# Gate products of a hybrid diffusion layer as three products of rounded parts and rests, with weights in chunks and modulation rows in micro pieces

## The chip, the cores and the metric

One of the eight cores of a Trainium2 chip runs the whole kernel. It has TensorE (PE; its weight loads are a row of their own, PEld), VectorE (DVE), ScalarE (ACT), GpSimd (POOL) and a queue engine SP that issues DMAs. The metric is the device time of one execution in microseconds (us). The kernel before took 2959.66 us as the median of three runs (2944.14 to 2967.16).

## The reference

The reference is one inference step of two trunk layers over 128 context tokens and 512 latent tokens, 640 rows of width 1024. In each layer the input is normalised and modulated (`h`), multiplied by `w_in`, and feeds four branches: a spatial gate, a depthwise convolution of 31 taps, a two-way RWKV scan and a windowed attention. The four results are projected, gated and summed. What the change touches:

```python
h = rmsnorm(x, lp['norm1_g']) * (1 + mod[:, 1, None]) + mod[:, 0, None]
...
proj = jnp.einsum('blnw,nwd->blnd', branches, lp['w_branch'])
gates = jax.nn.sigmoid(h @ lp['w_gate'] + lp['b_gate']).reshape(B, L, N_BRANCH, D_MODEL)
out = jnp.einsum('blnd,blnd->bld', gates, proj) @ lp['w_out']
...
x = x + mod[:, 2, None] * mix
h = rmsnorm(x, lp['norm2_g']) * (1 + mod[:, 4, None]) + mod[:, 3, None]
```

`mod` are six rows of 1024 for each of two token groups, the product of silu(c) and a weight matrix of 1024 x 6144. After the mixing comes a mixture of 16 experts, which the change does not touch. All is float32.

## The kernel before

Each engine has its own program, written out by hand; semaphores tie them. A hardware loop runs the body twice, once per layer. One layer goes through these stages (us of layer 2 in the profiled execution): modulation rows and `h` (from 1447), `z = h @ w_in` (to 1677), gMLP (to 1700), convolution (to 1758), attention (to 1893), scan in five steps (to 2366), norm of the scan (to 2396), projection and mixing, `w_out`, router, experts (to 2905).

The gates (`h @ w_gate`, 64 pieces of 128 columns by 320 tokens, each a sum of 8 products) and the last 8 of the 12 modulation slots (products of a 2-column stationary operand with 512 moving columns) are not a stage of their own. They are cut into **parts** (`PARTS`, 152 of them), and TensorE runs a few parts wherever it would wait for other engines: `behind(lo, hi)` (L847) in TensorE's program, `behind_out` (L1332) in ScalarE's, which copies or applies the sigmoid and lets SP store the gate piece in DRAM. The constants of L71 say how many parts lie in which stage: 4 before the spatial gate, 22 under the convolution, 4 under its norm, 5 under each of five attention blocks, 19 in each of five scan steps. A part is half of a gate piece or half of a slot's rows (4 products), or a slot's columns. Gates are plain float32 products of `h` and a weight slot of 2 MB in `ring`. `w_in`, `w_out` and the experts already go as three products of fp32r operands: rounded weights with rounded rows, weights' rest with rounded rows, rounded weights with the rows' rest. ScalarE rounds the weights, VectorE makes the rest.

A scan step (`for s, blocks in enumerate(STEPS)`) is a chain over all engines: low-rank products (`wa_mm`), sigmoids, decay sums, exponentials, four transposes, small 64x64 products (`n_mm`), gram products of `bT` (banks 0 to 3) and then of `kT` (banks 4 to 7), which VectorE masks into `gb` and `gk`, then six levels, each with products X, a ScalarE copy, products Y and YT and two VectorE subtractions, then the tail. GpSimd makes the level masks `nl`. TensorE waits for both masks (`gb_done`, `gk_done`) before it goes on with parts and the levels. In each of the first five levels one part lies behind X and one behind YT.

GpSimd (L695 on) clears the paddings when `z` is done, stores two small outputs, waits for them (`cache_out`), and then issues four DMAs that fill the 13 MB of `expert_rows` in DRAM with zeros (L722).

## Time and profile before

| what | value |
|---|---|
| median of three runs | 2959.66 us (2944.14 to 2967.16) |
| the profiled execution | 2948.96 us, span 2947.2 us |
| mean granted TensorE clock | 0.923 of full speed |
| PE / PEld / DVE / ACT / POOL busy | 84% / 62% / 45% / 32% / 5% |
| chain that ended last | PE 24%, DVE 4%, issue 4%, ACT 2%, DMA 2% |

The busy share of TensorE is high nearly everywhere, but it is modelled from pipelined instructions, so intervals between starts, not durations, are the price of a product. A float32 product shows as two instructions (1024 gate products, 2048 rows), an fp32r product as one. Rows of the timeline merge equal neighbours ("x32"); the mark in brackets is the idle time before and what ended it.

### The profile page before, as it was taken

How to read it: one execution, taken by the hardware profiler on the slowest of the kernel's cores; microseconds unless marked ns; L12 is line 12 of the kernel's file. 1: busy time of each engine (PE TensorE's matmuls, PEld its weight loads, DVE VectorE, ACT ScalarE, POOL GpSimd, SP SyncE). 2: the span in 40 equal slices, each digit the busy share in tenths (PEclk: the TensorE clock that was granted, in tenths of full speed). 3: DMA queues.
4: the chain of work that ended last, by engine and by line, in shares of the span. 5: the costliest groups of instructions: out<-in, count | busy, mean ns of one | idle time of the engine just before them, and what ended most of it. 6: DMA issues, size and time to landing. Idle time of an engine off the chain costs nothing. (4 is left out here: it accounts for less than half of the span.)

```text
span 2947.2 us, 40917 instructions
## 1 busy us (share of the span) xinstructions
PE 2482.7 (84%) x16436; PEld 1838.4 (62%) x16436; DVE 1338.5 (45%) x1680; ACT 940.1 (32%) x1272; POOL 147.0 (5%) x147
## 2 busy tenths in 40 slices
PE   5998889899987984989669998989899979859991
PEld 2785566676665574777348755666667646747770
DVE  2226433332333743788442383323332255448783
ACT  3122332221121122777331313312222111337772
POOL 0000000000000002000100000001000000010001
PEclk8999999999998996999879998999999989879995
DMA  7117211120212504999732362102110144079996
GB/s 303 57 70 281 93 46 71 71 74 15 74 59 100 205 39 168 383 395 397 276 141 86 143 231 73 67 23 73 72 72 25 53 169 168 29 266 398 381 371 242
DMA packets 77279, 461.33 MB, mean 157 GB/s; under 512 B 8832, under 2 KB 25216, under 8 KB 46592
## 3 DMA queue, kind: packets, MB, share of 16 engines
q1 hardware_dynamic: 57888, 347.10, 30.9%
q0 software_dynamic: 9264, 75.91, 6.9%
q10 hardware_dynamic: 9936, 35.66, 3.0%
q8 instruction: 134, 2.20, 0.3%
q14 instruction: 57, 0.47, 0.0%
HBM read 389.95 MB, written 94.90 MB: 165 GB/s over the span
## 5 line engine op out<-in xcount | busy, mean ns | idle before, releaser
L784 PE MATMUL ps<-h,ring 128*128 128x320 f32 x2048 | 623.9, 456 | 24.8 <-ACT mod_cols L1329 12.8
L784 PEld LDWEIGHTS ps<-h,ring 128*128 128x128 f32 x2048 | 393.3, 198 | 194.8 <-issue 35.9
L784 PE MATMUL ps<-arena 64*64 64x64 f32 (+3 forms) x6608 | 388.2, 248 | 48.3 <-DVE arena L1822 14.3
L784 PEld LDWEIGHTS ps<-arena 64*64 64x64 f32 (+2 forms) x6608 | 296.5, 144 | 169.4 <-issue 134.8
L2053 DVE TENSOR_TENSOR we_lo<-arena,we_hi 128x2048 fp32r<-128x2048 f32 x150 | 339.3, 2290 | 94.1 <-ACT we_hi L1492 94.1
L787 PE MATMUL ps<-fix,arena 128*128 128x128 f32 x836 | 135.2, 307 | 177.9 <-DMA arena<-expert_rows 65.5
L1492 ACT CAST we_hi<-arena 128x2048 fp32r<-128x2048 f32 x150 | 283.2, 1911 | 3.7 <-DMA arena<-in_experts 3.3
L787 PEld LDWEIGHTS ps<-fix,arena 128*128 128x128 f32 x836 | 109.4, 158 | 205.2 <-DMA arena<-expert_rows 65.7
L784 PE MATMUL ps<-ring,small 128*2 128x512 f32 x384 | 178.9, 622 | 35.2 <-DMA ring<-in_stream 21.5
L784 PE MATMUL ps<-wz_hi,hz_hi 128*128 128x512 f32 (+1 forms) x480 | 181.1, 377 | 17.9 <-DVE h L1586 17.9
L1844 DVE TENSOR_TENSOR arena<-arena,ps 128x512 f32<-128x512 f32 x50 | 34.4, 687 | 355.5 <-PE ps L784 355.5
L784 PE MATMUL ps<-wz_hi,hz_lo 128*128 128x512 f32 (+1 forms) x480 | 181.0, 377 | 0.0
L784 PE MATMUL ps<-w_lo,hz_hi 128*128 128x512 f32 (+1 forms) x480 | 180.0, 375 | 0.0
L784 PE MATMUL ps<-we_hi,te_hi 128*128 128x512 f32 x400 | 159.3, 398 | 8.8 <-DVE te_lo L2058 8.8
L784 PE MATMUL ps<-we_lo,te_hi 128*128 128x512 f32 x400 | 158.5, 396 | 0.0
L784 PE MATMUL ps<-we_hi,te_lo 128*128 128x512 f32 x400 | 158.4, 396 | 0.0
L1344 ACT ACTIVATE arena<-ps,cols 128x320 f32<-128x320 f32 x128 | 66.8, 526 | 263.2 <-PE ps L784 191.2
L784 PEld LDWEIGHTS ps<-ring,small 128*2 128x2 f32 x384 | 31.8, 87 | 167.7 <-issue 129.9
L1441 ACT COPY arena<-ps 128x512 f32<-128x512 f32 x60 | 35.1, 586 | 295.3 <-PE ps L784 295.3
L1602 DVE TENSOR_TENSOR w_lo<-ring,wz_hi 128x2048 fp32r<-128x2048 f32 x24 | 55.0, 2292 | 140.7 <-ACT wz_hi L1312 140.7
L784 PEld LDWEIGHTS ps<-wz_hi,hz_hi 128*128 128x128 f32 x480 | 91.6, 191 | 35.0 <-issue 18.4
L735 POOL TENSOR_TENSOR arena<-arena,scan_masks 128x512 f32<-128x512 f32 x50 | 73.4, 1483 | 699.7 <-ACT arena L1436 534.6
(289 smaller groups left out, 3387.9 us busy)
## 6 DMA issues: line engine op xcount, KB each, us to landing
arena<-in_experts SPq DMA_DIRECT2D x150, 1024.0 KB, 8.9
ring<-in_stream SPq DMA_DIRECT2D x58, 2048.0 KB, 7.7
arena<-expert_rows SPq DMA_DIRECT2D x50, 512.0 KB, 7.2
expert_out<-rows ACTq DMA_DIRECT2D x50, 512.0 KB, 8.3
gates<-arena SPq DMA_DIRECT2D x128, 160.0 KB, 1.8
ring<-gates SPq DMA_DIRECT2D x16, 1280.0 KB, 5.4
x_kept<-x ACTq DMA_DIRECT2D x15, 512.0 KB, 12.4
arena<-in_wbranch POOLq DMA_DIRECT2D x2, 3584.0 KB, 12.1
```

Source lines behind the costliest of these rows:

```text
L735: nc.gpsimd.tensor_tensor(nl[lev % NLS].rearrange("p (d h) t -> p d h t", d=2), nb.rearrange("p (d h) t -> p d h t", d=2), over(masks, 2, ...
L784: return nc.tensor.matmul(out, lhsT, rhs, start=start, stop=stop)
L787: return nc.tensor.transpose(out, in_, ident)
L1344: A(stage[:, i % STAGES], bank(bk, HALF), ACT.Sigmoid, bias=col("bgate")[:, n * KT + f:n * KT + f + 1]).then_inc(sig_done, 2)
L1441: nc.scalar.copy(Xc.rearrange("p g t -> p (g t)"), bank(0)).then_inc(xm_done, 1)
L1492: nc.scalar.copy(we_hi[n % HIS], raw[n % RAW]).then_inc(piece_hi, 1)
L1602: V.tensor_tensor(half_in(w_lo, v), half_in(ring, v), wz_hi[v % 2].bitcast(F32), ALU.subtract).then_inc(wlo_done, 1)
L1844: V.tensor_tensor(Tc, Tc, by_problem[2], ALU.subtract).then_inc(tc_done, 1)
L2053: V.tensor_tensor(we_lo[n % RAW], raw[n % RAW], we_hi[n % HIS].bitcast(F32), ALU.subtract).then_inc(piece_split, 1)
```

## The change

The gate pieces become 24 products each: rounded weights and rests with rounded rows `hz_hi`, and rounded weights with the rows' rest, which three DMAs move from the x tile to places that stay free (`rests`, `rests_apart`, `rests_last`) once `z` is done. Weights come in 32 chunks of 512 KB (two gate pieces each) in two buffers; ScalarE rounds a chunk (`round_chunk`), GpSimd makes the rest of the first 16 of a layer, VectorE that of the other 16 (`rests_behind`). The 8 modulation slots become 64 micro pieces of 64 columns, one ahead of each gate piece, loaded one by one into a single buffer; they, and the first four slots too, now use a stationary operand padded to 32 columns, and the eight k-products go to four strips of 32 partitions. All fits in 128 parts, half a gate piece each: 26 under the convolution instead of 22, 13 per scan step instead of 19, one per level. The gram masks are made bank by bank: the second half of the `kT` gram comes after level 1, into the same banks as the first. GpSimd's level masks use two buffers instead of three.

```diff
-GMLP_PARTS, CONV_PARTS, LN_PARTS, ATT_PARTS, STEP_PARTS = 4, 22, 4, 5, 19
+GMLP_PARTS, CONV_PARTS, LN_PARTS, ATT_PARTS, STEP_PARTS = 4, 26, 4, 5, 13
...
+PARTS = [(i, part) for i in range(UNITS) for part in range(2)]
...
+POOL_CHUNKS = (units(closed(SCAN_AT)) - 1) // 2 + 2
...
+                for i, to in enumerate(rests):
+                    n = to.shape[1]
+                    sp.dma_start(to.bitcast(F32), hz_lo_t[:, rests_from[i]:rests_from[i] + n].bitcast(F32)).then_inc(rests_moved, 16)
+                load_micro(0)
+                for i in range(UNITS):
+                    if i < UNITS - 1:
+                        sp.wait_ge(mod_mm, now.value("mod_mm", SLOTS_MOD + i + 1))
+                        load_micro(i + 1)
+                    if i % 2 and i // 2 + 2 < CHUNKS:
+                        sp.wait_ge(gate_mm, now.value("gate_mm", 2 * (i + 1)))
+                        load_chunk(i // 2 + 2)
+                    sp.wait_ge(sig_done, now.next("sig_done", 2))
...
+                pool.wait_ge(rests_moved, now.value("rests_moved", 48))
                 pool.sem_inc(waits_settled, 1)
                 for f in range(FT):
...
+                pool.wait_ge(keys_ready, now.next("keys_ready"))
+                for q in range(POOL_CHUNKS):
+                    pool.wait_ge(whi_done, now.value("whi_done", 2 * SLOTS_IN + q + 1))
+                    nc.gpsimd.tensor_tensor(wg_lo[q % 2], wg[q % 2], wg_hi[q % 2].bitcast(F32), ALU.subtract).then_inc(pool_split, 1)
...
+                for i, part in PARTS[lo:hi]:
+                    q, n, at = i // 2, i % 8 // 2, i % 2 * HALF
                     if part == 0:
...
+                        if i >= 2:
+                            pe.wait_ge(sig_done, now.value("sig_done", 2 * (i - 1)))
+                        if i >= 3 and i % 2:
+                            micro_columns(q - 1, 6 + i % 2)
+                        micro_rows(i)
+                        if i == 0:
+                            pe.wait_ge(rests_moved, now.value("rests_moved", 48))
+                        if i % 2 == 0:
+                            name, value = now.gate_split(q)
+                            pe.wait_ge(pool_split if name == "pool_split" else wlo_done, value)
+                    hi_w, lo_w = [t[q % 2].rearrange("p (k c) -> p k c", k=KT) for t in (wg_hi, wg_lo)]
+                    out = bank(6 + i % 2, HALF)
+                    for k in range(4 * part, 4 * part + 4):
+                        mm(out, hi_w[:, k], hz_hi[:, k, at:at + HALF], k == 0, False)
+                        mm(out, lo_w[:, k], hz_hi[:, k, at:at + HALF], False, False)
+                        ins = mm(out, hi_w[:, k], h_lo(k, at), False, k == KT - 1)
...
-                    pe.wait_ge(gb_done, now.next("gb_done"))
-                    pe.wait_ge(gk_done, now.next("gk_done"))
-                    behind(closed(part + 6), part + 8)
+                    gram(0, bT, 0)
+                    gram(1024, bT, 1).then_inc(gram_mm, 1)
+                    pe.wait_ge(tc_done, now.value("tc_done", s * (INNER + 1) + 1))
+                    pe.wait_ge(nc_done, now.next("nc_done"))
+                    gram(2048, kT, 0).then_inc(gram_mm, 1)
+                    behind(closed(part + 6), part + LEVELS_FROM)
...
+                    nc.scalar.copy(micro_row[q % 2][:, at:at + MICRO], bank(bk)[:, HALF:HALF + MICRO]).then_inc(mod_rows, 1)
+                    if i >= 3 and i % 2:
+                        micro_column_out(q - 1, bk)
...
+                    if i % 2 == 0 and 2 <= i // 2 + 1 < CHUNKS:
+                        round_chunk(i // 2 + 1)
```

TensorE from the end of `z` to the spatial gate's products (those of `arena,cols` that wait for `vn_done`). Before:

```order
L784 MATMUL ps<-wz_hi_53,hz_lo 128x128
L858 REGISTER_ALU [waits z_dve,z_act]
L784 MATMUL ps<-ring,small 2x512 [waits slot0_loaded]
L784 MATMUL ps<-ring,small 2x512 x7
L784 MATMUL ps<-h,ring 128x320 [waits slot1_loaded]
L784 MATMUL ps<-h,ring 128x320 x7
L784 MATMUL ps<-arena,cols 128x320 [waits vn_done]
```

Of the change, up to the first four of the 48 gate products that stand ahead of the same `vn_done`:

```order
L896 ISA [waits z_dve,z_act]
L840 MATMUL ps<-arena,silu_c_padded 32x64 [waits micro_loaded]
L840 MATMUL ps<-arena,silu_c_padded 32x64 x7
L917 ISA
L920 ISA [waits rests_moved]
L840 MATMUL ps<-hz_hi,wg_hi_54 128x320 [waits pool_split]
L840 MATMUL ps<-hz_hi,wg_lo_52 128x320
L840 MATMUL ps<-rests,wg_hi_54 128x320
```

The first gate piece now waits for the moved rests and for GpSimd's split of chunk 0, where it waited for a loaded slot.

GpSimd of the change, from the end of `z` on (`z_act`, `z_dve`); the rows before differ only in that they have no `rests_moved` and no `TENSOR_TENSOR` there:

```order
L750 ISA [waits z_act,z_dve]
L754 MEMSET x 128x15 [waits rests_moved]
L757 MEMSET x 128x1536
L765 DMA out_new_k<-arena 128x128
L766 DMA out_new_v<-arena 128x128
L773 DMA expert_rows<-in_stream 64x16384 [waits cache_out]
L773 DMA expert_rows<-in_stream 64x16384 x2
L773 DMA expert_rows<-in_stream 16x8192
L777 REGISTER_ALU [waits keys_ready]
L778 TENSOR_TENSOR wg_lo_52<-ring,wg_hi_54 128x1024 [waits whi_done]
```

The split of chunk 0 stands behind the outputs' wait and the zero fill.

TensorE in a scan step, from the small products of `n_mm` to Y of level 0 (third step). Before:

```order
L784 MATMUL ps<-arena 128x256 x8
L1036 REGISTER_ALU [waits modc_done,mod_rows]
L784 MATMUL ps<-arena 128x256 [waits nc_done,tc_done]
L784 MATMUL ps<-arena 128x256 x7
L784 MATMUL ps<-fix,combT 128x2 [waits mod_rows,gk_done,gb_done]
L784 MATMUL ps<-h,ring 128x320 [waits modc_done,slot1_loaded]
L1050 REGISTER_ALU [waits tc_done]
L784 MATMUL ps<-arena 64x64 [waits nl_ready]
L784 MATMUL ps<-h,ring 128x320 x4
L784 MATMUL ps<-arena 64x64 [waits xm_done]
```

Of the change:

```order
L840 MATMUL ps<-arena 128x256 x8
L840 MATMUL ps<-arena 128x256 [waits nc_done,tc_done]
L840 MATMUL ps<-arena 128x256 x3
L1108 REGISTER_ALU [waits tc_done]
L1110 REGISTER_ALU [waits gram_done]
L840 MATMUL ps<-arena 64x64 [waits nl_ready]
L840 MATMUL ps<-arena 64x64 x15
L840 MATMUL ps<-arena,silu_c_padded 32x64 [waits micro_loaded]
L840 MATMUL ps<-hz_hi,wg_hi_55 128x320 [waits wlo_done]
L840 MATMUL ps<-arena 64x64 [waits gram_done]
```

X of level 0 now waits for one mask (`gram_done`) instead of four; the column product and the gate part ahead of it are gone.

## Rows read from the trace of the kernel before

**Rows 1.** Windows of layer 2: us, busy PE, PEld, DVE, ACT, POOL, granted clock, DMA
```profile
1700.00:1758.30 58.30, 51.93 (x168) 31.83 (x169) 52.19 (x62) 6.00 (x17) 0.00 (x0) 0.92 0.73 252
...
1892.60:2365.80 473.20, 432.91 (x4599) 314.46 (x4599) 147.85 (x258) 99.83 (x176) 37.30 (x26) 0.96 0.16 58
```

**Rows 2.** Timeline, PE: start, us, line, tiles, count; float32 parts, then fp32r pairs
```profile
1847.43 8.78 PE L784 MATMUL ps<-h,ring 128*128 128x320 f32 x32
2187.26 7.03 PE L784 MATMUL ps<-ring,small 128*2 128x512 f32 x16
...
182.20 0.39 PE L784 MATMUL ps<-wz_hi,hz_lo 128*128 128x512 f32 x1
182.42 0.39 PE L784 MATMUL ps<-wz_hi,hz_hi 128*128 128x512 f32 x1
...
219.98 0.28 PE L784 MATMUL ps<-wz_hi,hz_lo 128*128 128x128 f32 x1
220.09 0.28 PE L784 MATMUL ps<-wz_hi,hz_hi 128*128 128x128 f32 x1
```

**Rows 3.** Timeline, PE, a scan step of layer 2 from n_mm into the levels
```profile
2107.78 3.09 PE L784 MATMUL ps<-arena 64*64 64x64 f32 x80 [1.43 <-DVE arena L1822]
...
2118.72 4.08 PE L784 MATMUL ps<-h,ring 128*128 128x320 f32 x8 [0.90 <-ACT mod_cols L1329]
2122.73 1.15 PE L784 MATMUL ps<-arena 64*64 64x64 f32 x32
2123.81 2.42 PE L784 MATMUL ps<-h,ring 128*128 128x320 f32 x8
2126.16 2.08 PE L784 MATMUL ps<-arena 64*64 64x64 f32 x64
...
2130.52 1.15 PE L784 MATMUL ps<-arena 64*64 64x64 f32 x32
...
2184.55 1.99 PE L784 MATMUL ps<-arena,scan_sums 128*128 128x256 f32 x8 [0.66 <-ACT arena L1423]
```

**Rows 4.** Timeline, DVE and POOL, the masks of that step
```profile
2112.08 4.61 DVE L1629 TENSOR_TENSOR x<-ps,scan_masks 128x1024 f32<-128x1024 f32 x4
...
2109.72 4.80 POOL L735 TENSOR_TENSOR arena<-arena,scan_masks 128x512 f32<-128x512 f32 x3 [71.58 <-ACT arena L1436]
```

**Rows 5.** The page's groups on ScalarE: an expert piece rounded, a gate piece's sigmoid
```profile
L1492 ACT CAST we_hi<-arena 128x2048 fp32r<-128x2048 f32 x150 | 283.2, 1911 | 3.7 <-DMA arena<-in_experts 3.3
...
L1344 ACT ACTIVATE arena<-ps,cols 128x320 f32<-128x320 f32 x128 | 66.8, 526 | 263.2 <-PE ps L784 191.2
```

**Rows 6.** DMA issues, KB, us to landing: stretches in the zero fill, then whole page
```profile
gates<-arena SPq DMA_DIRECT2D x1, 160.0 KB, 30.9
expert_rows<-in_stream POOLq DMA_DIRECT2D x1, 512.0 KB, 43.4
...
gates<-arena SPq DMA_DIRECT2D x1, 160.0 KB, 23.1
...
ring<-in_stream SPq DMA_DIRECT2D x58, 2048.0 KB, 7.7
gates<-arena SPq DMA_DIRECT2D x128, 160.0 KB, 1.8
```

**Rows 7.** Timeline of layer 2 after z: POOL, then PE, then DVE
```profile
1677.46 0.34 POOL L703 MEMSET x<- 128x15 f32 x6 [212.63 <-DVE arena L594]
...
1686.48 2.18 POOL L722 DMA_DIRECT2D expert_rows<-in_stream  x4 [5.21 <-DMA out_new_v<-arena]
...
1690.10 2.32 PE L784 MATMUL ps<-arena,cols 128*128 128x320 f32 x8
...
1700.78 52.46 DVE L1697 SCALAR_TENSOR_TENSOR x<-x,cols 128x655 f32<-128x655 f32 x60
```

**Rows 8.** Timeline of the two layer starts: PE in layer 1, DVE in layer 2
```profile
51.63 4.70 PE L784 MATMUL ps<-fix,arena 2*128 2x2 f32 x32
...
1493.17 0.17 DVE L1571 TENSOR_SCALAR small<-small 128x5 f32<-128x5 f32 x1 [5.92 <-issue]
```

321 lines of the change are left out of this document (179 added, 142 removed).

## Prediction

> **What bounds the kernel now.** I read the windows by stage first, since the change acts in four of them: the opening after `z`, the convolution, the attention and the scan. The scan of one layer takes 473.20 us, 94.6 per step, and TensorE is busy for 432.91 of them [rows 1]: it is TensorE's program, parts included, that sets the step. The convolution stage takes 58.30 us [rows 1], and VectorE's taps fill 52.46 of them without a gap [rows 7]; TensorE's 22 parts lie under them and end a little later. Then I read the prices from the timeline. Two gate pieces (32 rows, since a float32 product shows as two) take 8.78 us with the last one's tail [rows 2], 4.3 each. One modulation slot takes 7.03 [rows 2]. In a scan step two things matter. The small products start at 2107.78 and X of level 0 starts at 2122.73, 14.95 later [rows 3]: in between TensorE waits for VectorE's four gram masks (4.61 us, [rows 4]), runs the columns and then one gate part which takes 4.08 instead of 2.15 because the array has just idled [rows 3]. And a level repeats after 7.79 (2122.73 to 2130.52): X 1.08, a part 2.35 (2123.81 to 2126.16), Y and YT 2.01, a part 2.35 [rows 3].
>
> **Price of a new gate piece.** 24 fp32r products of 320 columns. At 512 columns one starts 0.23 us after the other (182.20, 182.42; over a long run 0.228), at 128 columns 0.11 [rows 2]. 512 columns at 2.4 GHz are 0.213, so 0.015 is on top; 320 columns then cost 0.133 + 0.015 = 0.148. A straight line between both rows gives 0.170, the price of the wider product 0.228. I take 0.148, as a product that wide is paid by its columns: 3.55 us a piece against 4.3.
>
> The Trainium skill (TensorE: Matmul & The Clock Gate, LDWEIGHTS) has a weight load of 128 columns at 128 / 1.2 = 107 ns. The 0.11 of the 128-column products agrees with it, so those would be bound by the load, and a load of 107 would hide under 133 ns of columns; if it were added instead, a product would cost 0.24 and a piece 5.8. No row here has 320 columns of fp32r.
>
> **Price of a micro piece.** 8 products, 16 rows, of 64 columns, on four strips. X of a level is 32 such rows on two halves of the array in 1.08 us, 0.034 each [rows 3], so about 0.55; if the strips did not overlap, 64 x 4 columns at 2.4 GHz eight times, 0.85. Between tiles of other shape something is lost: 8 rows of a gate part take 2.35 between small products and 2.15 in a row [rows 3, 2], 0.2. So a part without a micro piece costs 2.0 in a level, with one 2.7, and a whole piece about 4.45 including its column product. 64 pieces are 285 us per layer where parts were 64 x 4.3 + 8 x 7.03 + 8 = 340.
>
> The Trainium skill (TensorEngine Tiling (Array Packing), Key Properties) says that changing the tiling mode drains the array, which speaks against 64 pieces instead of 8 slots. The 0.2 of [rows 3, 2] agrees. Two changes for each piece would be 26 us per layer at the very most; inside the levels a change is there anyway.
>
> **The opening, per layer.** `z` ends near 1677 and the spatial gate's products start at 1690.10 [rows 7]. Now the first gate piece stands ahead of them and waits for GpSimd's split of chunk 0. What stands ahead of it: the rests, 2.6 MB, with chunk 1 3.1 MB; 2 MB take 7.7 us [rows 6], so 11, to about 1688 (no row moves SBUF to SBUF; 7 to 20 us bound it). GpSimd's own path to the zero fill is 9.0 us (1677.46 to 1686.48) and 2.2 for issuing it [rows 7]: 1699. A split of 1024 columns: three of 512 took 4.80 [rows 4], so 3.2: 1702. Two pieces, the first partly at the slow clock after some 25 us of idling (+1.8, the difference seen in [rows 3]): 1712. The spatial gate starts 21 us later than before, and so does the convolution on VectorE: 1722 to 1774.
>
> **The convolution, per layer.** The zero fill of 13 MB starts 9 us after the rests, at 1697. Before, its last transfer landed 43.4 us after issue, and the small gate stores issued inside it landed after 30.9 and 23.1 us instead of 1.8 [rows 6]. Nothing on the critical path was loaded then. Now piece 2 needs a micro load issued near 1708, behind a gate store on the same queue, piece 4 a chunk issued at 1712. I let both land when the fill ends, a few us sooner than before as no 2 MB slot shares it: 1738. Then pieces 2 and 3, to 1748, and eleven more. A pair repeats not at 8.9 but at 9.6: after its first piece (4.45) ScalarE copies, takes the sigmoid (0.53) and rounds the next chunk (half of 1.91, [rows 5]), 2.0 with hand-overs, and GpSimd splits it, 3.2. 5.5 x 9.6 = 52: TensorE leaves the convolution at 1800, not at 1758: **+42**. VectorE, done at 1774, is not the bound.
>
> The Trainium skill (DMA: Bandwidth & Descriptors, Arbitration) has each engine switch between queues packet by packet. A store or micro load has 8 rows per engine, the fill 13 rows of up to 64 KB; 43.4 / 13 = 3.3 us a row, eight turns 27, near the 23 to 31 seen.
>
> **Norm and attention.** Parts there cost as much as before (25 parts: 12.5 x 4.45 = 56 against 55 with one slot and a half among them). In blocks with four parts under the softmax the next piece follows at once, while ScalarE, back from its exponentials, still has to take a sigmoid, round and wait for GpSimd: about 4 us in two blocks. **+8**.
>
> **The scan.** Third step as the pattern. (a) n_mm to X(0): the identity is added 4.3 after 2107.78, one mask is 4.61 / 4 = 1.15, X starts at 5.7 instead of 14.95: -9.2; in steps two and four a part stands there, -7.0. (b) Levels: five times 7.79 becomes 1.08 + 2.0 or 2.7 + 2.01, 5.45 on average, -11.7, plus half a gram, 0.75; in the last level the part now lies ahead of YT and VectorE's finish is bare, +1: -10; steps two and four have a part more, -8.5. (c) Ahead of n_mm the sigmoids bind (TensorE waited 0.66 for them even with two parts, [rows 3]), so one part less there gives nothing; later 10 to 11 us of parts instead of a slot and a piece and a half give -2.5. Sum: 3 x 21.7 + 2 x 18 = 101; taken as **-100** per layer. VectorE's splits (1.2 us each, about three a step) and ScalarE's roundings fall into idle time there: VectorE is busy for 147.85 of 473 [rows 1].
>
> **Norm of the scan**: four parts, 9 us, under about 17 of VectorE: nothing. **Layer starts.** In layer 1 the columns follow the rows of four slots at 51.63 [rows 8]; a slot falls from 7 to 9 us to about 2, and two of them lie on the path: **-13**. In layer 2 VectorE's 1493.17 [rows 8], the end of the experts, binds: 0.
>
> **Sum.** Per layer +42 + 8 - 100 = -50; twice, and 13: 113. 2947.2 - 113 = 2834 of span; the execution is 1.8 above its span and 0.4% below the median, so the median comes to 2847.
>
> **Rivals.** *Forecast*, 0.57: 2790 to 2900. *The scan gains half*, 0.14: ScalarE's and VectorE's new work sits in program order ahead of the masks and transposes; a rounding that waits for its piece's sigmoid holds `tildeT_act`. For it: TensorE already waits 1.43 for VectorE's copy at 2107.78 [rows 3]. Against it: the idle time above. +100: 2945. *The loads are not held up by the fill*, or GpSimd's path is shorter, 0.13: the convolution ends near 1781, -20 each: about 2805; against it 23.1 and 30.9. *Slower: a 320-column fp32r product costs what a 512-column one does*, 0.228: a piece then takes 5.5 + 0.9, 1.9 more, on about 50 exposed pieces per layer, +190: 3037. It turns into a loss once the product costs more than 113 / (2 x 50 x 24) above 0.148, that is 0.195. For it: nothing but the lack of a row; against: the 128-column row shows that width matters. 0.08. That the change doesn't do what it says (three rounded products no cheaper than one float32) is this one in a milder form: at 0.179 a piece costs 4.3 and only the idle time is won: +75: 2922. 0.08.
>
> **Numbers.** 2847. The range has to reach over the milder form and half of the lost scan: 2770 to 2945. About 1% is what a measurement of this kernel can tell from no change, that is 2930 and 2989: faster 0.79, same 0.12, slower 0.09.
>
> **What would show it.** Starts of the gate products 0.148 apart; the spatial gate near 1711 in layer 2 less the 13 us; TensorE waiting for `micro_loaded` or the split in the zero fill; a convolution stage of about 90 us; scan steps of 72 to 77 us; X of level 0 less than 8 us after n_mm. Wrong if a step stays above 85 us or the fill holds the loads beyond its end.

## Result and the profile after

The changed kernel takes 2911.15 us (median of 4 runs, 2901.87 to 2915.99), the kernel before 2958.59 (4 runs): ratio 0.9837, 95% interval 0.9813 to 0.9862. It is faster by 1.6%, or 47 us. The forecast was 2847, a gain of 113. All times here and below are medians of executions that lie within 1.5% of the fastest one of their kernel; a single execution, of 2973.7 us with the fill in the scan (section 1), does not and is left out.

Where the 113 went is read off the marks that the forecast used, in the two profiled executions (spans 2947.2 and 2898.7, so 48.5 us):

| stretch | before | after | change | forecast |
|---|---|---|---|---|
| start to the end of `z`, layer 1 | 230.3 | 226.0 | -4.3 | -13 |
| `z` to scan, layer 1 | 212.1 | 269.9 | +57.8 | +50 |
| scan, layer 1 | 480.4 | 389.0 | -91.4 | -100 |
| scan's end to `z` of layer 2 | 600.0 | 607.2 | +7.2 | 0 |
| `z` of layer 2 | 154.2 | 153.8 | -0.4 | 0 |
| `z` to scan, layer 2 | 215.6 | 266.0 | +50.4 | +50 |
| scan, layer 2 | 477.4 | 410.0 | -67.4 | -100 |
| rest | 577.2 | 576.8 | -0.4 | 0 |

What was slow in the forecast is slow: the opening and the convolution together cost what they were to cost. The scan gave back less, and most of what is missing is in one layer. The windows of layer 2 after (us, busy PE, PEld, DVE, ACT, POOL, granted clock, DMA), from the end of `z`: opening, convolution, norm with attention. They answer to [rows 1]:

```profile
1645.90:1687.71 41.81, 16.66 (x108) 14.76 (x108) 11.16 (x26) 16.16 (x21) 10.05 (x17) 0.67 0.84 293
1687.71:1768.93 81.22, 56.66 (x533) 53.80 (x533) 59.78 (x60) 14.31 (x36) 15.35 (x6) 0.85 0.56 174
1768.93:1911.91 142.98, 113.50 (x931) 105.08 (x928) 49.17 (x79) 57.12 (x120) 20.08 (x9) 0.92 0.26 78
```

And the whole scans of the kernel after, layer 1 and layer 2, each with TensorE's 5192 or 5193 products:

```profile
495.87:884.88 389.01, 363.96 (x5192) 330.66 (x5192) 171.14 (x280) 112.09 (x207) 39.63 (x26) 0.95 0.19 58
1911.91:2321.88 409.97, 386.34 (x5193) 351.86 (x5193) 171.15 (x280) 112.36 (x207) 39.62 (x26) 0.89 0.18 55
```

With the same instructions, one layer at a granted clock of 0.95 and the other at 0.89, the two are 21 us apart. VectorE, ScalarE and GpSimd are busy for the same time to 0.3 us; only TensorE's busy time grows, by 22. The kernel before had 480.4 us at 0.96 and 477.4 at 0.96. One step shows it more sharply, the fourth of each layer:

```profile
726.06:803.75 77.69, 73.39 (x1069) 67.19 (x1065) 33.87 (x56) 22.41 (x43) 8.29 (x5) 0.98 0.23 67
2157.89:2242.37 84.48, 80.85 (x1067) 74.37 (x1065) 33.86 (x56) 22.53 (x43) 8.29 (x5) 0.88 0.21 62
```

Before, this step took 95.3: 17.6 less in layer 1, for which the forecast said 18. The third step took 94.2 and takes 72.5 in layer 1 (clock 0.97), 21.7 less, exactly the forecast; in layer 2 it takes 81.0 at 0.88.

**Where in a step the clock falls.** TensorE's timeline (start, us, line, tiles, form, count) at the end of the third step, first in layer 1:

```profile
712.89 0.68 PE L840 MATMUL ps<-arena 64*64 64x64 f32 x16
714.57 1.11 PE L840 MATMUL ps<-scan_state_scaled,arena 64*128 64x64 f32 x16 [1.01 <-issue]
715.61 2.00 PE L840 MATMUL ps<-arena,x 128*128 128x64 f32 x16
717.54 1.11 PE L840 MATMUL ps<-scan_state_scaled,arena 64*128 64x64 f32 x16
718.58 2.00 PE L840 MATMUL ps<-arena,x 128*128 128x64 f32 x16
720.41 1.95 PE L840 MATMUL ps<-x,arena 128*128 128x64 f32 x16
```

and then in layer 2:

```profile
2137.90 0.68 PE L840 MATMUL ps<-arena 64*64 64x64 f32 x16
2139.59 1.11 PE L840 MATMUL ps<-scan_state_scaled,arena 64*128 64x64 f32 x16 [1.01 <-issue]
2140.62 2.15 PE L840 MATMUL ps<-arena,x 128*128 128x64 f32 x16
2142.70 1.97 PE L840 MATMUL ps<-scan_state_scaled,arena 64*128 64x64 f32 x16
2144.60 3.67 PE L840 MATMUL ps<-arena,x 128*128 128x64 f32 x16
2148.07 3.62 PE L840 MATMUL ps<-x,arena 128*128 128x64 f32 x16
```

Both begin alike. In layer 2 every group from 2142.70 on takes 1.8 times as long: 3.67 for 2.00 is the level of 1.2 GHz for that of 2.4. What TensorE did before it fell: small products, a bare wait of 1.01 us for VectorE's T, small products again. It stays low through the 15 us up to the next step's wide products (2157.89). In the kernel before, a gate part stood between the last YT products and these (it was started at 2163.76 there), covering that wait; the change put the part ahead of YT. The prediction saw that ("VectorE's finish is bare, +1") and priced the wait alone.

The windows of the whole tail of the first step, from its first product with `scan_state_scaled` to the next step's wide products, show what a dip costs, in layer 1 and in layer 2:

```profile
560.76:572.25 11.49, 10.80 (x129) 10.33 (x129) 0.00 (x0) 2.46 (x3) 0.00 (x0) 1.00 0.17 54
1976.49:1995.47 18.98, 18.29 (x129) 17.57 (x129) 0.00 (x0) 2.46 (x3) 0.00 (x0) 0.55 0.10 33
```

Three of layer 2's five tails are like this (19.0, 18.3 and 19.5 us), none of layer 1's (11.5 to 13.4). By their granted clocks, 27 of the 44 us of clock that layer 2's scan lost lie in its tails, where the kernel before lost 2 of 17.

**The opening and the zero fill.** TensorE's waits there, and the rows that end them:

```profile
1657.22 0.66 PE L840 MATMUL ps<-arena,silu_c_padded 128*32 128x64 f32 x16 [11.34 <-DMA arena<-in_mod_stream]
1666.87 0.64 PE L840 MATMUL ps<-hz_hi,wg_hi 128*128 128x320 f32 x1 [8.99 <-POOL wg_lo L778]
...
1676.55 2.32 PE L840 MATMUL ps<-arena,cols 128*128 128x320 f32 x8
...
1706.01 0.65 PE L840 MATMUL ps<-arena,silu_c_padded 128*32 128x64 f32 x16 [21.03 <-DMA arena<-in_mod_stream]
```

`z` ends at 1645.9. The spatial gate comes 30.7 us behind it (before 13.1: 1690.10 in [rows 7] less 1677.0), and the third piece's micro load is there 60.1 us behind it; the forecast had 61. What was issued inside the fill in that stretch, to landing:

```profile
ring<-in_gate_stream SPq DMA_DIRECT2D x1, 512.0 KB, 30.4
gates<-arena SPq DMA_DIRECT2D x1, 160.0 KB, 30.3
```

which is the 30.9 and 23.1 of [rows 6] again, now with TensorE waiting for a load of the same queue.

**The gate products.** Starts at the full clock, then at half of it:

```profile
1673.91 0.31 PE L840 MATMUL ps<-hz_hi,wg_hi 128*128 128x320 f32 x1
1674.06 0.31 PE L840 MATMUL ps<-hz_hi,wg_lo 128*128 128x320 f32 x1
1674.20 0.31 PE L840 MATMUL ps<-rests,wg_hi 128*128 128x320 f32 x1
...
1707.02 0.47 PE L840 MATMUL ps<-hz_hi,wg_lo 128*128 128x320 f32 x1
1707.29 0.47 PE L840 MATMUL ps<-rests,wg_hi 128*128 128x320 f32 x1
1707.56 0.47 PE L840 MATMUL ps<-hz_hi,wg_hi 128*128 128x320 f32 x1
```

1673.91 to 1676.40 are 17 steps of 0.147 us (forecast 0.148). At half the clock the step is 0.268.

### The profile page after: what moved, and what is told of

Same layout as the page of the kernel before. It is cut to its first block, busy times and chain, and to the rows that moved or that the text cites. A ratio compares the mean times of both kernels' runs of the same rounds, so it can differ in the third digit from the quotient of the medians.

```text
span 2898.7 us, 47925 instructions
## 1 busy us (share of the span) xinstructions
PE 2342.9 (81%) x19252; PEld 1988.7 (69%) x19252; DVE 1401.9 (48%) x1713; ACT 1009.0 (35%) x1448; POOL 229.6 (8%) x179
## 4 chain that ended last, share of the span: by engine, by line
PE 60%; DMA 12%; DVE 10%; issue 9%; ACT 6%; POOL 1%; SPq 1%; ACTq 0%; DVEq 0%; POOLq 0%
PE ps L840 57%; DMA arena<-in_mod_stream 4%; PE ps L843 3%; DMA arena<-in_experts 3%; ACT we_hi L1579 3%; DVE we_lo L2158 1%; DMA x_kept<-x 1%; DMA arena<-expert_out,slots 1%; POOL expert_rows L814 1%; DMA expert_out<-rows 1%; DMA rests_last<-hz_lo 1%; DVE arena L2188 1%; DVE small L1836 1%; ACT arena L1496 0%; DMA arena<-expert_rows 0%
## 5 line engine op out<-in xcount | busy, mean ns | idle before, releaser
L840 PE MATMUL ps<-arena 64*64 64x64 f32 (+3 forms) x6608 | 423.4, 251 | 31.5 <-DMA arena<-in_wbranch 12.5
L840 PEld LDWEIGHTS ps<-arena 64*64 64x64 f32 (+2 forms) x6608 | 325.9, 147 | 130.2 <-issue 110.2
L840 PE MATMUL ps<-hz_hi,wg_hi 128*128 128x320 f32 x1024 | 346.5, 338 | 18.1 <-POOL wg_lo L778 18.1
L840 PE MATMUL ps<-hz_hi,wg_lo 128*128 128x320 f32 x1024 | 327.6, 320 | 0.0
L840 PE MATMUL ps<-rests,wg_hi 128*128 128x320 f32 x768 | 248.0, 323 | 0.0
L840 PEld LDWEIGHTS ps<-hz_hi,wg_hi 128*128 128x128 f32 x1024 | 202.9, 198 | 33.2 <-POOL wg_lo L778 18.5
L840 PEld LDWEIGHTS ps<-hz_hi,wg_lo 128*128 128x128 f32 x1024 | 203.6, 199 | 0.0
L840 PEld LDWEIGHTS ps<-rests,wg_hi 128*128 128x128 f32 x768 | 154.4, 201 | 0.0
L1421 ACT COPY combT<-ps 128x64 f32<-128x64 f32 x128 | 26.9, 210 | 347.6 <-PE ps L840 347.4
L840 PE MATMUL ps<-arena,silu_c_padded 128*32 128x64 f32 x2048 | 58.6, 236 | 97.3 <-DMA arena<-in_mod_stream 97.3
```

What stands on the lines that cost most here:

```text
L840: return nc.tensor.matmul(out, lhsT, rhs, start=start, stop=stop)
L1421: nc.scalar.copy(micro_row[q % 2][:, at:at + MICRO], bank(bk)[:, HALF:HALF + MICRO]).then_inc(mod_rows, 1)
```

## The experiments

Each kernel is an edit of the changed kernel, at 2911.2 us. Ratios are to the kernel before, with their 95% intervals. A clock of 0.95 is the mean granted clock of a stretch, as the windows give it. The clock lost in a stretch is its length times one less the granted clock.

### 1. What holds the loads: the size of the fill's rows, or its place

```diff
-                    pool.dma_start(rows_dram[at:at + n], nothing[0:n]).then_inc(rows_zeroed, 16)
+                    pool.dma_start(rows_dram[at:at + n].rearrange("(a b) d -> b a d", a=64), nothing[0:n].rearrange("(a b) d -> b a d", a=64)).then_inc(rows_zeroed, 16)
```

> The changed kernel with the zero fill cut into rows of 4 KB instead of 64 KB; same bytes, same queue, same place. Theory (the fill holds the loads because every transfer of 8 rows per DMA engine takes turns with rows of 64 KB): the third micro load lands a few us after its issue instead of when the fill ends, so TensorE's wait of 21 us between the opening and the third gate piece shrinks to under 6 us in each layer, and the median falls by 25 to 40 us, from 2911 to about 2875 to 2885. Rival (the fill holds them by its bytes, 13 MB at the full rate of the engines, whatever the size of its rows): the wait stays at 15 to 21 us and the median within 10 us of 2911. A second rival: GpSimd has to write 16 times as many descriptors, its split of chunk 0 comes later and eats the gain.

Measured: 2899.4 us (2887.8 to 2906.5), ratio 0.9806 (0.9771 to 0.9841). The long wait is 2.58 us:

```profile
1696.35 0.65 PE L840 MATMUL ps<-arena,silu_c_padded 128*32 128x64 f32 x16 [2.58 <-DMA arena<-in_mod_stream]
```

but the next loads wait too (1.89, 3.62 and 2.40 us), and the stage from the first tap to the transposes is 72.2 and 72.9 us instead of 80.7 and 81.2. So the size of the rows makes the long wait; the shorter ones stay. The Trainium skill (DMA: Bandwidth & Descriptors, Arbitration) has an engine change queues after a whole packet; smaller rows shortening the wait agrees with that, and the 5 to 6 us that the stage is still longer than with the fill taken out of it (67.6 and 67.0, below) suggest that sharing the bytes costs as well. The forecast of 25 to 40 us off the median was missed: it gained 12 where 17 came back in this stage, and the intervals of the two ratios overlap. In the profiled execution both scans ran at 0.89 and took 410.0 and 410.7 us, 22 more than the changed kernel's two.

The fill at another place, behind GpSimd's last chunk split, in the first scan step:

```diff
+                pool.wait_ge(keys_ready, now.next("keys_ready"))
+                for q in range(POOL_CHUNKS):
...
                 nothing = a["stream"][DEPTH * (SLOTS - SLOTS_BEHIND - SLOTS_BACK):].rearrange("s p (r d) -> (s p r) d", d=D)
...
-                pool.wait_ge(keys_ready, now.next("keys_ready"))
-                for q in range(POOL_CHUNKS):
...
```

> The changed kernel with the zero fill issued by GpSimd after its last chunk split, at the start of the scan, and otherwise unchanged (64 KB rows). Theory (rows of 64 KB hold every micro and chunk load that is issued while they run): the wait of 21 us in the convolution goes, the split of chunk 0 is ready 2 us earlier, but one to three of the loads of the first scan step land after 20 to 30 us and TensorE waits there; the gain per layer is 21 + 2 less 10 to 30, the median between 2870 and 2920. Rival (only the convolution has loads without slack; in the scan a piece takes so long that the held loads are in time): a full 40 to 46 us off, about 2867.

Measured: 2944.5 us (2915.5 to 2958.8, 9 runs), 0.9959 (0.9926 to 0.9992). The convolution stage is 67.7 and 67.3 us, 13 to 14 shorter, and the first scan step is 98.9 in both layers (76.4 and 83.6 in the changed kernel). In layer 2's first step TensorE waited for micro loads (us in total, times, longest):

```profile
PE ps L840 <- DMA arena<-in_mod_stream: 18.7, 2, 11.7
```

The wait moved with the fill. The median lies 25 us above the range that was expected; the runs scatter over 43 us, the profiled one (2915.5) is the fastest of them, and why this kernel scatters most is open.

The fill where nothing on the path is loaded, when the branch mix is done:

```diff
                 pool.dma_start(Xt[:, :], x_kept_dram).then_inc(x_back, 16)
+                pool.wait_ge(mix_done, now.value("mix_done", 4 * KT))
+                pool.sem_inc(waits_settled, 1)
+                nothing = a["stream"][DEPTH * (SLOTS - SLOTS_BEHIND - SLOTS_BACK):].rearrange("s p (r d) -> (s p r) d", d=D)
...
```

> The changed kernel with the zero fill (64 KB rows, as it was) issued by GpSimd only when the branch mix of the layer is done, beside the output projection, where DMA is idle and no micro piece or chunk is loaded any more; nothing else. Theory (the fill alone makes the wait of 21 us in the convolution, and moving it into the first scan step only moved the wait): the wait goes, the first scan step stays near 76 to 84 us, so 15 to 20 us per layer come back and the median is about 2875 to 2882. Rival (what the loads miss in the convolution is not the fill but the single micro buffer and the queue order): the wait stays over 10 us and the median is above 2895. A second rival: the fill now delays the expert pieces or the rows sent to them: the stretch from the scan's end to the experts' end, 514.5 us, grows by 10 to 20 us and eats the gain.

Measured: 2880.2 us (2872.2 to 2900.1), 0.9752 (0.9692 to 0.9812): 31 us below the changed kernel. The third piece's micro rows follow the transposes at once,

```profile
1681.24 3.27 PE L844 MATMUL ps<-fix,arena 128*128 128x128 f32 x20 [2.10 <-DVE arena L1779]
1684.44 0.66 PE L841 MATMUL ps<-arena,silu_c_padded 128*32 128x64 f32 x16
```

the stage is 67.6 and 67.0 us, and the first rival falls: the single micro buffer was not the cause of the long wait. So does the second: from the scan's end to the experts' end it is 514.4 us in layer 1, where it was 514.5. What ends the convolution now is VectorE, for whose taps TensorE waits before it transposes their result:

```profile
1754.30 2.39 PE L844 MATMUL ps<-fix,x 128*128 128x128 f32 x10 [9.27 <-DVE x L1791]
```

### 2. The opening: GpSimd's split first

```diff
                 pool.wait_ge(rests_moved, now.value("rests_moved", 48))
                 pool.sem_inc(waits_settled, 1)
+                split_chunks(0, 2)
                 for f in range(FT):
...
-                for q in range(POOL_CHUNKS):
+                split_chunks(2, POOL_CHUNKS)
```

> The changed kernel with GpSimd's splits of chunks 0 and 1 moved ahead of its fills of padding, its cache outputs and the zero fill; nothing else. Theory (at the opening the first gate piece waits for GpSimd's path, 9 us from the rests to the split): the first gate piece starts 7.5 us earlier and the opening takes 34 instead of 41.8 us; the third piece's micro load now leaves before the fill and is not held, the fourth's is, so that of the wait of 21 us some 4 us more go: median 2888 to 2898. Rival (the next wait takes it over: the fill, starting 2 to 5 us later, ends that much later, and the convolution starts its parts when the fill ends in any case): the opening is shorter, the wait behind it longer, the median within 8 us of 2911.

Measured: 2926.7 us (2918.0 to 2937.2), 0.9889 (0.9837 to 0.9942), slower than the changed kernel by 16. The opening is 34.2 us instead of 41.8, and the next wait took it:

```profile
1691.51 0.64 PE L846 MATMUL ps<-hz_hi,wg_hi 128*128 128x320 f32 x1 [1.41 <-POOL wg_lo L745]
...
1729.00 0.33 PE L846 MATMUL ps<-arena,silu_c_padded 128*32 128x64 f32 x4 [19.41 <-DMA arena<-in_mod_stream]
```

The stage behind it grew from 81 to 91 us: the rival's mechanism is right, though the median lies outside its 8 us. The fill, later by the two splits, lands 65 us behind the end of `z` instead of 59. The rest of the loss is in the scans (419.4 at a clock of 0.86, 403.4 at 0.91), where six of ten tails took 18 to 21 us.

### 3. Why the clock falls in the scan

The part of the last level back behind YT:

```diff
                         ins.then_inc(x_mm, 1)
-                        behind(*level_parts(part, lev))
+                        if lev < INNER:
+                            behind(*level_parts(part, lev))
...
                         ins.then_inc(yt_mm, 1)
+                        if lev == INNER:
+                            behind(*level_parts(part, lev))
```

> The changed kernel with the gate part of a scan step's last level moved behind the last YT products, where the kernel before had it; nothing else. Theory (the granted clock falls in the 13 us at the end of a step that have a bare wait and no gate part, and that explains why the scan of layer 2 took 410.0 us with a mean clock of 0.89 against 389.0 us at 0.95 in layer 1): the clock dips of 10 to 20 us at the ends of the steps of layer 2 disappear or become short, both scans take 380 to 392 us, and the median falls by 10 to 25 us. Rival (the dips come from the level structure as a whole or from something outside the core's program): the dips move or stay, both scans sum to 790 to 800 us as before, and the median stays within 6 us of 2911, plus or minus the bare wait of 1 us per step that goes.

Measured: 2882.2 us (2878.6 to 2889.2), 0.9761 (0.9728 to 0.9795), 29 us below the changed kernel, a little more than expected. The two scans:

```profile
491.60:879.50 387.90, 365.31 (x5193) 331.91 (x5193) 171.18 (x280) 112.05 (x207) 39.53 (x26) 0.94 0.19 58
1915.80:2309.00 393.20, 370.99 (x5193) 337.65 (x5193) 171.15 (x280) 112.19 (x207) 39.54 (x26) 0.93 0.19 57
```

The longest tail is 15.4 us. Layer 2's third step is 73.0 us at 0.97 (81.0 at 0.88), and its tail starts at full speed:

```profile
2135.80 1.11 PE L840 MATMUL ps<-scan_state_scaled,arena 64*128 64x64 f32 x16
2136.84 2.00 PE L840 MATMUL ps<-arena,x 128*128 128x64 f32 x16
```

No instruction was added or removed; only the place of 12 wide products changed. The two scans are 17.9 us shorter together, and 14 of these are clock (63 us lost before, 49 now). The profiled executions are only 16 us apart; the traces do not show where the rest of the median's 29 lies. The edit also takes away the bare wait, 1 us a step. To tell the clock from the wait, work that nobody needs was added instead, with the part left where the change had put it:

```diff
+            def warm(n):
+
+                for _ in range(n):
+                    mm(bank(4, HALF), hz_hi[:, 0, 0:P], hz_hi[:, 0, 0:HALF])
...
+                    warm(4)
                     pe.wait_ge(gram_done, now.value("gram_done", 4 * s + 4))
...
                     ins.then_inc(u_mm, 1)
+                    warm(4)
...
                         mm(by_row_half(0, g), gk[:, g, 1, :], v_of(g), False, False)
+                    warm(4)
...
                     ins.then_inc(sa_mm, 1)
+                    warm(4)
```

> The changed kernel with 16 products more per scan step (four ahead of the wait for T, four behind U's products, four behind the outputs' first half, four behind SA's): fp32r, 128 x 128 by 320 columns, into a bank that nobody reads. They compute nothing that is used and cost 16 x 0.147 = 2.4 us per step at the full clock, less what falls into waits, 20 us over the ten steps. Theory (the end of a step loses the clock because its products are small): the dips at the ends of steps vanish and the 21 us by which layer 2's scan is longer than layer 1's go, so added work costs nothing: median 2895 to 2915 with a mean clock of 0.91 or more. Rival (the clock dips have another cause): 15 to 20 us slower than the changed kernel, about 2928, at an unchanged mean clock.

Measured: 2898.7 us (2894.3 to 2902.8), 0.9822 (0.9791 to 0.9853). 160 more products, and 12 us less than the changed kernel's median. The intervals of the two ratios overlap, so what is sure is that the added work cost nothing. The mean granted clock of every execution here (0.895 to 0.901) is above that of every one of the changed kernel (0.883 to 0.890). The scans, and under them the tail of layer 2's first step:

```profile
496.70:890.50 393.80, 373.60 (x5273) 338.61 (x5273) 171.18 (x280) 112.16 (x207) 39.59 (x26) 0.96 0.19 57
1922.90:2319.40 396.50, 376.14 (x5273) 341.11 (x5273) 171.19 (x280) 112.14 (x207) 39.62 (x26) 0.95 0.19 56
...
1987.49:2000.20 12.71, 12.65 (x141) 11.94 (x141) 0.00 (x0) 2.47 (x3) 0.00 (x0) 1.00 0.15 49
```

All ten tails ran at 1.00. The two scans take 790.3 us with 24 us of added work at the full clock, against 799.0 without it; less of it where the work falls into waits, up to 32 us of the changed kernel's two scans were clock. The granted clocks give 29 (63 us lost there, 34 here), all of it in the tails.

The traces of all kernels agree. Seven have the part ahead of YT (the changed one and those of sections 1, 2, 4 and 5): of their 70 tails 28 took 18 us or more. Of the 40 tails of the four kernels with the part behind YT and without idle products none took more than 15.4, and the 20 tails of the two kernels with idle products ran at 1.00. So it is shown that wide products in the tail keep its clock up. Not separated is whether the wide products count because they cover the bare wait or because they stand among small ones, and what decides that one tail dips and another of the same kernel does not stays open.

The Trainium skill (TensorE: Matmul & The Clock Gate, HAM oscillation — how this bites in real kernels) tells of a clock that falls when a kernel waits for DMA again and again. The opening agrees as far as its first wait goes (11.34 us for a micro load; the second, 8.99 us, is for GpSimd's split; clock 0.67). The ends of the scan steps do not fit it: there TensorE waits for no DMA and for nothing longer than 1.01 us, and the clock falls all the same.

### 4. Is TensorE's program the bound?

```diff
-                        mm(out, lo_w[:, k], hz_hi[:, k, at:at + HALF], False, False)
-                        ins = mm(out, hi_w[:, k], h_lo(k, at), False, k == KT - 1)
+                        ins = mm(out, lo_w[:, k], hz_hi[:, k, at:at + HALF], False, k == KT - 1)
```

> The changed kernel with the third product of every gate step left out (the rounded weights times the activations' rests), so two products of 320 columns where there were three; it leaves that part of the gates' value out. Theory (TensorE's program, gate parts included, sets the length of a scan step and mostly that of the attention; in the convolution the hand-over to ScalarE and GpSimd begins to bind): 8 x 0.147 = 1.18 us per piece; 32 pieces in a scan give 38 us, 12 in the attention 14, 17 in front of and under the convolution 8 to 14, per layer 60 to 66: median 2911 - 120 to 132, about 2780 to 2791. Rival (with a third fewer dense products the clock is granted less, or the small operations between the engines bind once the parts are thinner): half of it or less, above 2840, with steps over 76 us.

Measured: 2843.9 us (2832.4 to 2855.1), 0.9619 (0.9566 to 0.9671). 67 us less, for 150 us of products taken out of both layers. That is half of what the theory said and within the rival's number, though its steps of over 76 us are not there on average (74.4 and 75.0):

```profile
482.50:854.60 372.10, 339.03 (x4936) 303.53 (x4936) 170.85 (x280) 111.75 (x207) 39.60 (x26) 0.92 0.21 60
1885.00:2259.90 374.90, 340.87 (x4936) 305.44 (x4936) 170.88 (x280) 111.68 (x207) 39.57 (x26) 0.91 0.21 60
```

A scan has 256 products less, 37.6 us at the full clock. In layer 1 TensorE's busy time fell by 24.9 and the stage by 16.9, with the clock at 0.92 instead of 0.95; in layer 2, with 0.91 instead of 0.89, the stage fell by 35.1. Together 52 of 75 us came back, so in the scan the theory is mostly right. From the end of `z` to the scan, where another 75 us of products went, only 17 came back (256.4 and 262.2 us instead of 269.9 and 266.0). The convolution stage did not move (82.1 and 82.9 us): there, from the third piece on, TensorE waits for micro loads in layer 2 eleven times, 39.9 us in total, where it waited six times and 27.3. The quicker units meet the single micro buffer and the order of its queue (argued from these waits; no run has two buffers). "So many products times their price" overrates any saving here, mine too.

### 5. The start of layer 2

In the changed kernel the stretch from the experts' last product to `z` of layer 2 is 92.7 us (90.9 to 93.4 in the six kernels of sections 1 to 3), in the kernel before 84.9. The gathers of expert rows landed 13.9 us after issue before, and now:

```profile
arena<-expert_out,slots POOLq DMA_INDIRECT x10, 23.5
```

The queue's loads of the first two `z` slots were held until the norm's variance instead:

```diff
-                for _ in range(SLOTS_MOD):
+                for i in range(SLOTS_MOD):
                     sp.wait_ge(mod_mm, now.next("mod_mm"))
+                    if i == SLOTS_MOD - RING:
+                        sp.sem_inc(waits_settled, 1)
+                        sp.wait_ge(var_ready, now.next("var_ready"))
```

> The changed kernel where the queue's loads of the first two slots of z wait until the norm of the layer's x is begun (the semaphore of its variance); nothing else. In every kernel with the change the stretch from the experts' end to z of layer 2 takes 91.5 to 93.4 us, before 84.9; the ten gathers of expert rows land 23.5 us after issue, before 13.9. Theory (the shorter modulation products free the ring sooner, so 4 MB of z's weights are issued beside the gathers and share the DMA engines with them): gathers land after 12 to 17 us again, the stretch falls to 82 to 88 us, median 5 to 9 us lower, 2902 to 2906. Rival (the gathers are slow for another reason, or z's weights are then late themselves): the stretch stays at 91 to 95 us or grows, median 2908 to 2925.

Measured: 2908.9 us (2900.2 to 2930.2), 0.9851 (0.9790 to 0.9912). The gathers land in time again,

```profile
arena<-expert_out,slots POOLq DMA_INDIRECT x10, 14.3
```

and the stretch is 83.3 us, as the theory says; the median does not resolve it. One reason is in the stretch between the output projection and the experts, which takes 70.8 to 72.3 or 77.9 to 78.4 us with the same instructions (once 74.4; 72.1 and 77.9 in the two layers of the kernel with fill rows of 4 KB). The router and the mask rows run at one clock or the other. The first row is the kernel with three edits of the next section, the second the one with four, both layer 2, from the projection to the slots:

```profile
2429.70:2469.00 39.30, 26.67 (x165) 25.97 (x164) 23.31 (x73) 15.92 (x18) 0.00 (x0) 0.73 0.15 54
...
2420.30:2465.90 45.60, 32.12 (x165) 31.44 (x164) 23.35 (x73) 16.73 (x19) 0.00 (x0) 0.63 0.12 47
```

### 6. Together

The fill beside the output projection, and the last level's part behind YT:

> The changed kernel with both edits: the zero fill beside the output projection, and the part of the last level behind YT. The second alone gave 2882 on the other kernel set (29 us off). If the two causes are separate, the gains add: 2911 - 29 - 30 to 35 = 2847 to 2855. If the clock is what matters and the convolution without its wait only brings other alignments of the clock's dips, the sum falls short by 10 us or more: 2860 to 2875.

Measured: 2848.8 us (2840.7 to 2856.2), 0.9623 (0.9574 to 0.9672). 62 below the changed kernel, where the parts gave 31 and 29: within the scatter they add. With the split first as well:

> The zero fill beside the output projection, the part of the last level behind YT, and GpSimd's splits of chunks 0 and 1 ahead of its other work at the opening. Alone, the last edit took 7.6 us off the opening and lost them to a longer wait behind the fill (2926.7). Theory (the fill was what took them): without a fill in the convolution the opening's 7.5 us per layer stay gained: 2848.8 - 15 = about 2834. Rival (VectorE's taps, which stop while GpSimd splits, or the rests' path take it over): 2843 to 2855.

Measured: 2836.5 us (2833.5 to 2853.0, 6 runs), 0.9605 (0.9563 to 0.9646). The opening is 34.1 us in both layers (39.5 and 39.1 without this edit) and the convolution stays at 67.2 and 67.5: with the fill gone, nothing behind the opening takes its gain, 5 us per layer. The median is 12 us lower where the same edit alone had lost 16, but the runs of the two kernels and their intervals overlap. And with the wait of the `z` slots:

> The three edits of the kernel before in this list and the wait of z's first two slots for the norm's variance. Alone, that last edit shortened the stretch from the experts' end to z of layer 2 from 92.7 to 83.3 us, but its median, 2908.9, was only 2 us lower, since the clock in the first scan and the experts' start went the other way. Theory (the 9 us are real and the rest of that run was the scatter of the clock): 2834 - 8, about 2826, and the stretch at 82 to 86 us. Rival (what the start of the layer gains is lost again behind it, for example in slots of z that are late): no lower than the kernel with three edits, within 4 us.

Measured: 2835.3 us (2827.7 to 2846.7, 6 runs), 0.9588 (0.9549 to 0.9627). The stretch is 84.1 us instead of 93.0, but the medians are 1.2 apart, which does not tell the two kernels apart. These two are the fastest kernels of the study, 4.1% below the kernel before and 75 us below the change as it was made.

Nine idle products per step on top of the first kernel of this section:

```diff
                     ins.then_inc(u_mm, 1)
+                    warm(3)
...
                     ins.then_inc(sa_mm, 1)
+                    warm(3)
```

> The kernel with the fill beside the output projection and the last level's part behind YT (2848.8), with nine idle products per scan step at its end (fp32r, 320 columns, into a bank that nobody reads; they cost 9 x 0.147 = 1.3 us a step, 13 in all). With the part behind YT the scans took 389.7 and 386.5 us at a mean clock of 0.943 and 0.951. Theory (what is left of the dips stands at the ends of the steps): the mean clock goes to 0.97, 10 to 14 us come back and the added work is just paid: 2842 to 2856. Rival (the dips that are left stand elsewhere): 10 to 15 us slower, 2859 to 2864, at an unchanged clock.

Measured: 2865.3 us (2861.0 to 2873.3), 0.9679 (0.9632 to 0.9726), 16 slower, as the rival said. In the profiled execution both layers also had the 78 us of section 5. Both scans ran at 0.95 and took 393.8 and 393.9 us, where the same kernel without them had 389.7 and 386.5. All ten tails ran at 1.00 (the same kernel without the idle products had lost 11 us of clock in them), but outside the tails 38 us of clock were lost instead of 30. Once the real part stands behind YT, warming the tail buys nothing: the dips that are left are elsewhere.

## Why the prediction was wrong, and where it was right

The sign, the places and most prices were right; the size was not. By its own steps:

- **Price of a gate piece**: right. 0.147 for 0.148, 3.78 us from the first product's start to the last one's end. The load of 128 columns hides under 320 columns; the sum of the two (0.24) is ruled out.
- **Micro piece**: 16 rows take 0.43 us with their tail, less than 0.55. The strips overlap. With it, a whole unit in the convolution repeats after 4.07 us instead of 4.45.
- **Opening**: the spatial gate, forecast 21 us later, came 17.6 later. GpSimd's split takes 2.33 us, not 3.2, and the rests were in 8.5 to 8.9 us, not 11.
- **Convolution**: the transposes of its result came 43.1 and 41.7 us later, counted from the end of `z`; forecast 42. The hold of the fill was right to a microsecond (60.1 us behind `z` for 61). A pair repeats after 9.2 to 9.4 us (forecast 9.6), and that is in part luck: the forecast had TensorE wait for ScalarE's rounding and GpSimd's split, and by the profile it waits for neither. After two units of 4.07 it waits 0.9 to 1.1 us for the micro load, which leaves behind a chunk load and a gate store of the same queue (issued at 1746.66, 1747.35 and 1747.93) and lands 3.6 us later. One thing was not seen: VectorE's taps took 60.8 us instead of 52.46, see below; TensorE was later than that, so it cost nothing.
- **Norm and attention**: forecast +8, measured +14.8 in layer 1 and +8.8 in layer 2. The granted clock was 0.87 and 0.92; before it was 0.92 and 0.91.
- **Scan**: this is the step that failed, with "VectorE's finish is bare, +1" as the term that was mis-sized. (a) X of level 0 ends 7.45 us after n_mm's start in layer 1's third step, instead of 16.03 ([rows 3]: 2122.73 + 1.08 less 2107.78), so -8.6 for -9.2. (b) A level repeats after 5.16 without a micro piece; forecast 5.1 to 5.8. (c) is not read by itself, but the sum fits: the step as a whole is 21.7 shorter, the fourth 17.6. Multiplied by five at the clock of before these give the 100. But the forecast took the clock as given. It asked of every microsecond whether it was on the path, and of none what TensorE's own speed would be without the wide products that were taken out or moved. Lost clock was 17 us in layer 2's scan before (477.4 at 0.964) and is 44 now (410.0 at 0.892): 27 of the 33 us that this scan fell short, and 25 of these lie in the tails. In place of +1 a step, the bare wait in a tail without wide products cost nothing more in some tails and 7 to 8 us in three of ten. In layer 1's scan the lost clock is 21 us before and 19 after, and the 8.6 us missing there lie in the second and the fifth step, which gained 14.0 and 16.0 for 18 and 21.7; some 4 us of that is clock (0.94 for 0.97, 0.93 for 0.96), part of the rest is the new work in the way of the chain (see the rivals).
- **Layer 1's start**: forecast -13, measured -4.3. The modulation slots became cheap (3.57 to 3.64 us for 7 to 9), but TensorE now waits for each of them to land, 6.63, 5.45 and 5.18 us:

```profile
22.67 3.59 PE L840 MATMUL ps<-ring,silu_c_padded 128*32 128x512 f32 x16 [6.63 <-DMA ring<-in_stream]
31.71 3.64 PE L840 MATMUL ps<-ring,silu_c_padded 128*32 128x512 f32 x16 [5.45 <-DMA ring<-in_stream]
40.53 3.64 PE L840 MATMUL ps<-ring,silu_c_padded 128*32 128x512 f32 x16 [5.18 <-DMA ring<-in_stream]
44.10 6.99 PE L840 MATMUL ps<-fix,arena 128*128 128x2 f32 x32
```

  The columns start 7.5 us earlier than at [rows 8], and they take 6.99 for 4.70, at a granted clock of 0.50 for 0.77. The step that failed is "a slot falls from 7 to 9 us to about 2, and two of them lie on the path": behind the product stood its load.
- **Layer 2's start**: forecast 0, measured +7.2. That VectorE's end of the experts binds was right, and the change reached it through the DMA engines: it frees the ring sooner, and 4 MB more run beside the gathers.
- **The rivals.** The milder form of the slower rival, three rounded products no cheaper than one float32, gave the nearest time, 2922, and "the scan gains half" the next, 2945. The nearness of the first is luck: a product costs 0.147 and not 0.179. The second has a mechanism that is there, but small: in layer 1's second step VectorE's split waits for ScalarE's rounding ahead of VectorE's copies of the transposes,

```profile
592.57 1.23 DVE L1697 TENSOR_TENSOR wg_lo<-ring,wg_hi 128x1024 fp32r<-128x1024 f32 x1 [1.52 <-ACT wg_hi L1403]
```

  and TensorE waits 2.43 us for them at 595.09, where it waited 1.43 before; in the fifth a split of 2.29 us stands ahead of the masks, for which TensorE waits 1.54 us. The scans gained 67 and 91%, and the larger loss is clock. No rival had the clock.

Together: 33 + 9 (scans), 9 + 7 (starts), 8 (attention of layer 1) make the 65 us between 113 and 48.5. What stays open is what decides whether a given dip happens. In one execution, of the kernel with the fill beside the output projection, the first step ran at 0.83 in layer 1 (84.4 us) and at 0.95 in layer 2 (74.9 us), and the scatter of the kernel with the fill in the scan has no explanation here.

## What to carry to other kernels

Taking dense products away from TensorE can be worth less than their price (67 of 150 us in section 4): look where the remaining ones stand, and keep some in a stretch of small products with a bare wait, since half the clock over the 18 to 20 us of such a tail cost 7 to 8 us and the wait 1. When a step is made cheaper, ask of each of its loads what it will now be issued beside, and of each cheap load what large transfer is running; here moving one fill of 13 MB to an idle stretch gave two thirds of what the whole change gave. And an edit that gained nothing because the next wait took it may gain once that wait is gone: try it again then.

## What was unexpected of the hardware

- **A tap of VectorE that meets a split of GpSimd stands still for it.** Durations of the taps (ns, least, median, most), after and then before:

```profile
L1790 DVE SCALAR_TENSOR_TENSOR x<-x,cols x120: 889/901/3054, 267.8 to 1747.6; 128x655 f32<-128x655 f32 x120
```

```profile
L1697 DVE SCALAR_TENSOR_TENSOR x<-x,cols x120: 895/900/902, 254.5 to 1752.3; 128x655 f32<-128x655 f32 x120
```

  One of them takes 2.15 us more, nearly the 2.33 to 2.52 of a split; 52.46 became 60.8 us with four taps of over 1.5 us, and 67.0 with seven (the fill beside the output projection). The Trainium skill (SBUF — State Buffer, SBUF: two separate sides) has an instruction of VectorE with two inputs in SBUF and one of GpSimd that reads SBUF lock a pair of ports for its whole length; the trace agrees. With the fill gone this is what bounds the convolution: TensorE waits 5.6 to 10.5 us for the last tap.
- **The clock is a coin toss for some stretches**: 71 to 72 or 78 us between projection and experts, 72 to 73 or 80 to 84 for the third scan step, from identical instructions. One stage can so differ by 21 us without any edit (389.0 and 410.0, the two scans of the changed kernel), more than most edits here gave; a single trace cannot tell the two apart.
- **Added work cost nothing**: 160 products that nobody reads, 24 us of them, and a median 12 us lower, with intervals that overlap.
